# Sliding-window scores in one VectorE instruction per head, and waits stated once, in a hybrid decoder layer

## The diff under test

Stage `sc` on VectorE: the mask's addition, the maximum, the scaling and the minimum with the sink become one `tensor_tensor_reduce` per head, which writes -(scores) x rq + mask back to the bank (the sign sits in the key gain, the mask is now +BIG) and leaves its minimum with -sink in `negm`. Stage `P` on ScalarE: the exponentials take scale -1.0 and start at `mx`; the sink's exponential comes after them and waits for its own value `es`. The planner's durations of the two stages become 1.2 us each, so all orders are planned anew. On every engine `e.wait_ge` becomes `passed.wait_ge`, which leaves out a wait for a value that this engine has already waited for on that semaphore.

```diff
+class Passed:
+    def __init__(self, e):
+        self.e, self.reached = e, {}
+    def wait_ge(self, sem, value):
+        if value > self.reached.get(sem.name, 0):
+            self.e.wait_ge(sem, value)
+            self.reached[sem.name] = value
...
-            s('DVE', 'sc', 2.1, pe('sc', c, hp), act('qa2', c))
-            s('ACT', 'P', 1.4, dve('sc', c, hp))
+            s('DVE', 'sc', 1.2, pe('sc', c, hp), act('qa2', c))
+            s('ACT', 'P', 1.2, dve('sc', c, hp))
...
             elif k == 'P':
-                e.wait_ge(*dve.at('mx', c, hp))
                 if hp or c > FULL:
-                    e.wait_ge(*pe.at('PT', *((c, hp - 1) if hp else (c - 1, 3))))
-                own()
-                e.activation(esnk[:, 2 * hp:2 * hp + 2], esnk[:, 2 * hp:2 * hp + 2], AF.Exp)
+                    passed.wait_ge(*pe.at('PT', *((c, hp - 1) if hp else (c - 1, 3))))
+                passed.wait_ge(*dve.at('mx', c, hp))
                 for g_ in range(2):
                     hd = 2 * hp + g_
-                    a = e.activation(Pb[:, g_, :], pb[:, g_ * 256:(g_ + 1) * 256], AF.Exp, bias=negm[:, hd:hd + 1], scale=rq[:, hd:hd + 1])
-                a.then_inc(*act.up('P', c, hp))
+                    e.activation(Pb[:, g_, :], pb[:, g_ * 256:(g_ + 1) * 256], AF.Exp, bias=negm[:, hd:hd + 1], scale=-1.0)
+                passed.wait_ge(*dve.at('es', c, hp))
+                e.activation(esnk[:, 2 * hp:2 * hp + 2], esnk[:, 2 * hp:2 * hp + 2], AF.Exp).then_inc(*act.up('P', c, hp))
...
-                e.scalar_tensor_tensor(gkq[:, :], gkq[:, :], 0.125, gkb[:, :], ALU.mult, ALU.mult)
+                e.scalar_tensor_tensor(gkq[:, :], gkq[:, :], -0.125, gkb[:, :], ALU.mult, ALU.mult)
...
             elif k == 'sc':
-                s3 = ps[:, :].rearrange("p (h n) -> p h n", n=256)
-                tt(s3, s3, swamb[:, 1 if c == FULL else 0, :].unsqueeze(1).to_broadcast([128, 2, 256]), ALU.add).then_inc(*dve.up())
-                own()
-                e.tensor_reduce(mx[:, hs], ps[:, :].rearrange("p (h n) -> p h n", n=256), AX.X, ALU.max).then_inc(*dve.up())
-                own()
-                e.scalar_tensor_tensor(mx[:, hs], mx[:, hs], -1.0, rq[:, hs], ALU.mult, ALU.mult).then_inc(*dve.up())
-                own()
-                tt(negm[:, hs], mx[:, hs], nsnk[:, hs], ALU.min).then_inc(*dve.up())
-                own()
-                tt(esnk[:, hs], snkb[:, hs], negm[:, hs], ALU.add).then_inc(*dve.up('mx', c, hp))
+                for hd in (2 * hp, 2 * hp + 1):
+                    s_ = ps[:, hd % 2 * 256:(hd % 2 + 1) * 256]
+                    w = e.tensor_tensor_reduce(s_, s_, swamb[:, 1 if c == FULL else 0, :], rq[:, hd:hd + 1], nsnk[:, hd:hd + 1], ALU.add, ALU.min, negm[:, hd:hd + 1])
+                w.then_inc(*dve.up('mx', c, hp))
+                own()
+                tt(esnk[:, hs], snkb[:, hs], negm[:, hs], ALU.add).then_inc(*dve.up('es', c, hp))
...
+    mybir.codegen_inst_isa_subclasses(nc)
```

More of the change, by code:

```diff
@@ L727, in _ @@
     def _(e):
+        passed = Passed(e)
         def xload(q):
@@ L743, in stage @@
                 if fc == 0:
[L745 to L748, removed]
+                    passed.wait_ge(*pe.at('s_OT'))
+                    passed.wait_ge(*act.at('s_yTs'))
+                    passed.wait_ge(*dve.at('s_yTm'))
+                    passed.wait_ge(*d_kv.at(2))
                 if fc >= 3:
-                    e.wait_ge(*act.at('fold', k - 3))
+                    passed.wait_ge(*act.at('fold', k - 3))
                 e.dma_start(out=wst[fc % 3], in_=wout_d[fc * 128:(fc + 1) * 128, :]).then_inc(d_wst[fc % 3].sem, 16)
@@ L878, in _ @@
             elif k == 'xs2':
-                e.wait_ge(*d_xsst.at(1))
-                e.wait_ge(*dve.at('xo', 31, 0))
-                e.wait_ge(*dve.at('xo', 31, 1))
+                passed.wait_ge(*d_xsst.at(1))
+                passed.wait_ge(*dve.at('xo', 31, 0))
+                passed.wait_ge(*dve.at('xo', 31, 1))
                 e.dma_start(out=xs, in_=xs1_d).then_inc(d_xs.sem, 16)
         for s in range(NSLOT):
[L884 to L891, removed]
+            passed.wait_ge(*d_st[s].at(len(range(s, SLOTS, NSLOT))))
+        passed.wait_ge(*d_xsst.at(2))
+        passed.wait_ge(*d_pout.at(5))
+        passed.wait_ge(*d_sstat.at(2))
+        passed.wait_ge(*d_kvold.at(2))
+        passed.wait_ge(*d_kv.at(2))
+        passed.wait_ge(*d_cout[0].at(4))
+        passed.wait_ge(*d_cout[1].at(4))
     @block.gpsimd
     def _(e):
+        passed = Passed(e)
         for it in P.orders['POOL']:
@@ L900, in _ @@
                 if n >= RING:
-                    e.wait_ge(*pe.last(users(n - RING)))
+                    passed.wait_ge(*pe.last(users(n - RING)))
                 if n in AFTER:
-                    e.wait_ge(*d_x[AFTER[n]].at(1))
+                    passed.wait_ge(*d_x[AFTER[n]].at(1))
                 e.dma_start(out=ring[:, n % RING, :], in_=by_pass(p, wgu1_d, wgux_d, wgu2_d)[j]).then_inc(d_w[n % RING].sem, 16)
@@ L929, in _ @@
                 m = it[1]
-                e.wait_ge(*d_rows.at(1))
+                passed.wait_ge(*d_rows.at(1))
                 for q in range(m - NSLOT + 1, m + 1):
-                    e.wait_ge(*d_st[q % NSLOT].at(q // NSLOT + 1))
+                    passed.wait_ge(*d_st[q % NSLOT].at(q // NSLOT + 1))
                 if m < FULL + 2:
-                    e.wait_ge(*dve.at('hn', m - 2))
+                    passed.wait_ge(*dve.at('hn', m - 2))
                 elif m == FULL + 2:
-                    e.wait_ge(*pe.last(('u', 1, 21, t) for t in range(len(tiles(1)))))
+                    passed.wait_ge(*pe.last(('u', 1, 21, t) for t in range(len(tiles(1)))))
                 else:
-                    e.wait_ge(*d_mst[xbuf(m)].at(xuse(m)))
+                    passed.wait_ge(*d_mst[xbuf(m)].at(xuse(m)))
                 e.indirect_dma_start(out=xmb(m), out_offset=None, in_=y_d[0:(m + 1) * 128, :],
@@ L1002, in _ @@
                 nt, nj = rows(p, i), len(GROUPS[gi])
-                e.wait_ge(*dve.last([('mul', p, j, t_) for j in GROUPS[gi] for t_ in range(len(tiles(p))) if i in chunks_of(p, t_)]))
+                passed.wait_ge(*dve.last([('mul', p, j, t_) for j in GROUPS[gi] for t_ in range(len(tiles(p))) if i in chunks_of(p, t_)]))
                 take(b, dve, 'acc', p, gi, i, half)
@@ L1119, in _ @@
                 take(b, dve, 'sm', c)
[L1120 to L1124, removed]
+                passed.wait_ge(*dve.at('SwT', c))
+                passed.wait_ge(*dve.at('wendb', c))
+                passed.wait_ge(*dve.at('nTb', c - 1))
+                passed.wait_ge(*act.at('qT', c))
+                passed.wait_ge(*act.at('kM', c))
                 wendb = SC[c % 2][:, 44:46].bitcast(BF16)
@@ L1283, in _ @@
                 take(b, act, 's_yTs')
-                e.wait_ge(*act.at('s_PTb'))
-                e.wait_ge(*dve.at('s_PnT'))
-                e.wait_ge(*dve.at('s_Vd', 1))
+                passed.wait_ge(*act.at('s_PTb'))
+                passed.wait_ge(*dve.at('s_PnT'))
+                passed.wait_ge(*dve.at('s_Vd', 1))
                 for r in range(NS):
@@ L1294, in _ @@
                 take(b, dve, 's_xs', 1)
-                e.wait_ge(*act.at('s_yTs'))
-                e.wait_ge(*dve.at('s_yTm'))
-                e.wait_ge(*act.at('fold', 15))
+                passed.wait_ge(*act.at('s_yTs'))
+                passed.wait_ge(*dve.at('s_yTm'))
+                passed.wait_ge(*act.at('fold', 15))
                 for fc in range(8):
@@ L1305, in _ @@
     def _(e):
+        passed = Passed(e)
         def own():
-            e.wait_ge(*act.now())
-        e.wait_ge(*dve.at('consts'))
+            passed.wait_ge(*act.now())
+        passed.wait_ge(*dve.at('consts'))
         for it in P.orders['ACT']:
@@ L1369, in _ @@
                 ss, rt, rs = statS[:, 0:1], statS[:, 1:2], statS[:, 2:3]
-                e.wait_ge(*m_landed(c))
+                passed.wait_ge(*m_landed(c))
                 if c:
-                    e.wait_ge(*pe.at('tp', c - 1))
-                    e.wait_ge(*dve.at('hn', c - 1))
+                    passed.wait_ge(*pe.at('tp', c - 1))
+                    passed.wait_ge(*dve.at('hn', c - 1))
                 else:
-                    e.wait_ge(*dve.at('mixbeg'))
+                    passed.wait_ge(*dve.at('mixbeg'))
                 own()
@@ L1442, in _ @@
                 c = it[1]
-                e.wait_ge(*pe.at('D', c))
+                passed.wait_ge(*pe.at('D', c))
                 if c == FULL:
-                    e.wait_ge(*act.at('fold', 15))
-                e.wait_ge(*dve.at('cp', c))
+                    passed.wait_ge(*act.at('fold', 15))
+                passed.wait_ge(*dve.at('cp', c))
                 if c > FULL:
-                    e.wait_ge(*dve.at('SwT', c - 1))
-                    e.wait_ge(*dve.at('ssh', c - 1))
+                    passed.wait_ge(*dve.at('SwT', c - 1))
+                    passed.wait_ge(*dve.at('ssh', c - 1))
```

(56 more changed lines are left out.)

427 lines of the change are left out of this document (211 added, 216 removed).

## The program it belongs to

```python
def sink_softmax(s, sink):
    mx = jnp.maximum(jnp.max(s, axis=-1, keepdims=True), sink)
    p = jnp.exp(s - mx)
    return p / (jnp.sum(p, axis=-1, keepdims=True) + jnp.exp(sink - mx))

s = jnp.einsum('bnqkgd,bnskd->bnkgqs', qb, k_band) * (dh ** -0.5)   # 128 queries x 256 keys
s = jnp.where(mask, s, -jnp.inf)          # causal, and at most 128 back
p = sink_softmax(s, sink)
o = jnp.einsum('bnkgqs,bnskd->bnqkgd', p, v_band)
```

## Where the time went without the edit

| | before |
|---|---|
| median of 3 runs | 1933.82 us (1930.09 to 1941.19) |
| profiled execution, its own time | 1936.13 us |
| its span, slowest of 8 cores | 1934.6 us |
| TensorE matmul busy | 1807.0 us, 93% |
| VectorE busy | 1282.7 us, 66% |
| ScalarE busy | 1060.8 us, 55% |
| chain that ended last | TensorE 72%, VectorE 12%, ScalarE 6%, issue 5%, DMA 4% |

### Its profile

How to read it: one execution, slowest core, us unless ns; L and a number is a source line. 1 busy time by engine, 2 the same in 40 slices (tenths; PEclk the granted TensorE clock), 3 DMA queues, 4 the chain that set the end, 5 groups by cost and what they waited for, 6 DMA issues and landing times.

```text
span 1934.6 us, 44898 instructions; the slowest of 8 cores (1915.7 to 1934.6 us)
## 1 busy us (share of the span) xinstructions
PE 1807.0 (93%) x12882; PEld 1065.4 (55%) x12882; DVE 1282.7 (66%) x3234; ACT 1060.8 (55%) x2350; POOL 171.5 (9%) x270
## 2 busy tenths in 40 slices
PE   4999998998999999999999998999999899999998
PEld 3556554443445555655665665666655565665554
DVE  4442357877975777775687776687765777765444
ACT  5531146542245776755766766666755676564332
POOL 1001000000000100011110100100001000011110
PEclk9999998999998999999999999999999999999999
DMA  9955484355478543645643635634548465277554
GB/s 226 209 134 96 69 211 103 85 108 105 104 160 236 143 96 84 137 96 147 141 86 75 116 77 127 149 72 102 97 94 174 75 127 107 69 141 141 88 99 120
DMA packets 90642, 233.35 MB, mean 121 GB/s; under 512 B 8660, under 2 KB 30472, under 8 KB 89192
## 3 DMA queue, kind: packets, MB, share of 16 engines
q0 software_dynamic: 48048, 137.56, 40.9%
q1 hardware_dynamic: 42360, 92.93, 15.0%
HBM read 313.41 MB, written 45.65 MB: 186 GB/s over the span
## 4 chain that ended last, share of the span: by engine, by line
PE 72%; DVE 12%; ACT 6%; issue 5%; DMA 4%; DVEq 1%; ACTq 0%; SPq 0%
PE ps L1012 19%; PE ps L991 17%; PE ps L998 16%; PE ps L960 8%; PE ps L1191 4%; PE ps L966 2%; DMA sb_xr<-xin 2%; DVE sb_sg L1614 1%; DVE sb_scal L1614 1%; DVE sb_scal L1880 1%; DMA sb_wout<-sC 1%; DVE ps L1614 1%; DVE sb_actb L1614 1%; DVE sb_xr L1669 1%; PE ps L1165 1%
## 5 line engine op out<-in xcount | busy, mean ns | idle before, releaser
L991 PE MATMUL ps<-sb_hT,sb_ring 128*128 128x320 bf16 (+5 forms) x2640 | 474.3, 323 | 19.1 <-DVE sb_sg L1614 9.8
L998 PE MATMUL ps<-sb_hT,sb_ring 128*128 128x320 bf16 (+5 forms) x2640 | 469.5, 321 | 7.5 <-DVE sb_sg L1614 5.9
L1012 PE MATMUL ps<-sb_ring,sb_actb 128*128 128x512 bf16 x1892 | 435.8, 382 | 14.4 <-DVE sb_actb L1614 8.8
L991 PEld LDWEIGHTS ps<-sb_hT,sb_ring 128*128 128x128 bf16 x2640 | 252.8, 99 | 172.4 <-issue 31.4
L998 PEld LDWEIGHTS ps<-sb_hT,sb_ring 128*128 128x128 bf16 x2640 | 253.5, 98 | 158.2 <-issue 13.5
L1347 ACT ACTIVATE sb_sg<-ps 128x320 f32<-128x320 f32 (+5 forms) x276 | 132.7, 481 | 314.2 <-PE ps L991 239.4
L1012 PEld LDWEIGHTS ps<-sb_ring,sb_actb 128*128 128x128 bf16 x1892 | 180.4, 98 | 222.8 <-issue 27.9
L1669 DVE SCALAR_TENSOR_TENSOR sb_xr<-ps,sb_xr 128x512 f32<-128x512 f32 x344 | 230.9, 687 | 92.5 <-PE ps L1012 89.2
L1614 DVE TENSOR_TENSOR sb_actb<-sb_sg,ps 128x320 bf16<-128x320 f32 (+4 forms) x330 | 176.8, 537 | 119.8 <-PE ps L998 83.9
L1614 DVE TENSOR_TENSOR sb_sg<-sb_sg,ps 128x320 f32<-128x320 f32 (+5 forms) x276 | 148.2, 538 | 127.9 <-ACT sb_sg L1351 122.5
L960 PE MATMUL ps<-sb_win,sb_mix 128*128 128x512 bf16 (+1 forms) x1024 | 224.2, 365 | 5.4 <-DVE sb_mix L1614 3.7
(11 more groups left out here) (283 smaller groups left out, 2031.6 us busy)
## 6 DMA issues: line engine op xcount, KB each, us to landing
sb_ring<-wgu POOLq DMA_DIRECT2D x110, 512.0 KB, 7.3
sb_ring<-wd POOLq DMA_DIRECT2D x55, 512.0 KB, 8.5
sb_ring<-wgux POOLq DMA_DIRECT2D x44, 512.0 KB, 6.8
y<-sb_xr SPq DMA_DIRECT2D x43, 512.0 KB, 6.6
sb_mix<-win SPq DMA_DIRECT2D x8, 1426.0 KB, 15.0
sb_xr<-xin SPq DMA_DIRECT2D x22, 512.0 KB, 15.9
sb_ring<-wdx POOLq DMA_DIRECT2D x22, 512.0 KB, 6.6
x<-sb_xm SPq DMA_DIRECT2D x14, 512.0 KB, 3.0
```

What stands on the lines that cost most here:

```text
L991: m = e.matmul(ps[:, 0:w], wgu(p, j)[:, 0, dc, :], hTv(p)[:, dc, t0:t0 + w], start=dc == 0, stop=dc == 7)
L998: m = e.matmul(ps[:, 0:w], wgu(p, j)[:, 1, dc, :], hTv(p)[:, dc, t0:t0 + w], start=dc == 0, stop=dc == 7)
L1012: m = e.matmul(ps[0:nt, :], actv[:, jl, i * 128:i * 128 + nt], wd(p, gi, jl)[:, half * 512:(half + 1) * 512], start=jl == 0, stop=jl == nj ...
```

## Measured

Change in run time: -2.8%.

The changed kernel takes 1880.3 us (1879.1 to 1883.7) against 1934.4 us in the same comparison: ratio 0.972, 95% interval 0.969 to 0.975.

The account below looks back on a forecast made before the run. TensorE was taken to bound the kernel, busy 1807.0 of 1934.6 us. Taking 71 us off VectorE would return 16 of TensorE's 64 idle us; with the new order uncertain, 14 us was taken: 1920 us, range 1904 to 1935.

Parts of the forecast that it names:

- the first cause: Score stage on VectorE: shorter fused work lowers its load from 72% to about 66%, so TensorE waits less.
- The fused stage takes 71 us off VectorE: Score stage, 84 pairs of heads: 1710 ns against 860 each, 0.85 us less, 71 us over the kernel.
- the neighbours' durations: VectorE operations of 292 ns for 128 columns and 696 for 512, giving 430 ns for 256.
- Three gaps for ordered steps: VectorE's score stage: three ordered steps fewer per pair of heads, about 0.1 us of idle time each.
- A quarter of TensorE's 64 idle us comes back, 16 us: Sliding-attention stretch, 650 to 1800 us: lower VectorE load cuts TensorE's 64 idle us by a quarter, 16 us.
- queueing rule: Waiting behind other VectorE work goes as load over free share, falling from 2.5 to 1.9, a quarter.
- the granted clock gives little: TensorE between 650 and 1800 us: the granted clock is 0.99 there, so little can come from it.
- ScalarE loses almost nothing: Stage `P`: the same two exponentials of 552 ns stay; the sink's one moves off the way to them.
- The skipped waits are nearly free, since TensorE's sequencer runs ahead: Redundant waits: leaving them out gains nearly nothing, as TensorE's sequencer leads its matmuls; waits that end last remain.
- The new order can add or lose some microseconds: Order of work planned anew with the shorter stages: some microseconds either way.
- The strongest way to slower: Fused instruction takes some 850 ns, VectorE gains nothing, plan's 1.2 us stalls TensorE: 1945 us; slower had chance 0.09.

## Looking back

### Why the prediction was wrong

The forecast was 1920 us, 14 us faster, with 1904 to 1935 as range; measured were 1880.3 us, 54 us faster. The direction and the first cause were right; the size was a quarter of the real one, and one of the two causes had been put at nothing.

**Main cause.** The larger part was won by the fused score stage: with it alone, in the old order and with every wait kept, the kernel takes 0.984 of the time before (1904 against some 1935 us, 31 us). The second cause is the waits left out: alone they give 0.989 (1916 us, 21 us), and on top of the fused stage in the new order 26 us (1906 to 1880). Together 0.973, measured for the whole change 0.972. With every wait kept, the changed kernel takes 1906 us, inside the range; leaving them out took it below.

**"The fused stage takes 71 us off VectorE": mechanism right, too large.** The estimate was 430 ns for one fused instruction by the neighbours' durations. It takes 548 ns in the trace and follows its neighbour at 0.47 us, and VectorE's busy time fell by 50 us with the fused stage alone (1282.7 to 1232.7) and by 54 in the whole change. Three gaps for ordered steps went besides, as forecast, and the stage shrank from 2.27 to 1.34 us.

**"A quarter of TensorE's 64 idle us comes back, 16 us": mis-sized, the first failing step.** The forecast turned load into time by a queueing rule: 16 us for 71 us of load, 0.22 us for each us. When a useless reduction put 52 us of VectorE work back behind the fused stage, the kernel lost 21 us, 0.40 us for each (0.2 to 0.6 by the intervals, and a little less if the gap ahead of each reduction is counted as load). The fused stage alone gave 31 us for 50 us of VectorE's busy time. Between 650 and 1800 us TensorE's idle time fell by 32 us. And the 64 idle us were not all that could come back: TensorE's busy time for the same 12882 matmuls fell as well, from 1807.0 to 1786.0 us. The forecast's "the granted clock gives little" holds: on two cores with the same clock of 0.989, before and after, busy time fell from 1802.2 to 1784.6 us, with 300 ns for the mean matmul on both. The matmuls start closer together, so busy time had contained hold-ups that the forecast counted as work; what caused those was not told apart.

**"ScalarE loses almost nothing": wrong, with an effect on the time that stays open.** The exponentials' scale was a per-partition value from memory and became a constant; they fell from 552 to 468 ns, 84 ns each (every one of the 168 took at least 546 ns before and at most 502 after), and ScalarE's busy time from 1060.8 to 1039.9 us with the fused stage alone. The Trainium skill, ScalarE: Activation LUTs, section What ACT_TABLE_LOAD costs, states that each pointer operand of an activation adds about 93 ns; the 84 ns here agree with it nearly. With VectorE's load put back, 10 us of gain remained; how much of it is this, how much the shorter way to the exponentials and how much the gaps on VectorE that were not put back stays open.

**"The skipped waits are nearly free, since TensorE's sequencer runs ahead": wrong, the second failing step.** TensorE's queue did not hide its waits, and it is not the only queue with such waits. With the waits left out on TensorE alone the kernel took 0.996 (some 8 us), on ScalarE and VectorE alone 0.994 (some 11 us), on all 0.989. A passed wait took 0.07 us at the one place of the chain that was followed, and 4895 were gone; whether lighter loading of instructions has a part in the gain stays open. The profile's page had a hint of them before the change: 44898 instructions, where its engines' computing ones are 12882 weight loads, 12882 matmuls, 3234, 2350 and 270, together 31618; 13280 others remained, of which the 4895 were a part, and the forecast does not ask what they were. The Trainium skill, Perfetto Trace Analysis, section Identifying Dependency Chains, says that an instruction which waits on several engines may have semaphore instructions put ahead of it; the runs agree so far as waits stand here as instructions of their own: 4895 fewer with computing unchanged.

**"The new order can add or lose some microseconds": right where it was used.** With the fused stage it changed nothing (1905.5 and 1906.9 us against 1904.0). With the old five instructions it cost 32 us (1968.9 us, 1.017), since it counts on a stage of 1.2 us that takes 2.27.

**The strongest way to slower did not occur.** It had the fused instruction pass over its data twice, 850 ns; the trace shows 548.

### What to carry to other kernels

When an engine is 72% busy and its products gate a nearly saturated one, a microsecond off it can be worth some 0.4 us, as it was here, much more than its 12% of the chain suggests; measure that exchange rate by putting a known useless instruction in. Compare the page's instruction count with the computing instructions: part of a large rest is waits (4895 of 13280 here could go), and leaving out those that are already implied gained some 8 us on TensorE and 11 us on ScalarE and VectorE. Do not take the idle time of the bounding engine as all that can be won, since its busy time can contain hold-ups too. A planner's durations are part of the kernel: an order made for a stage of 1.2 us cost 1.7% while the stage took 2.27, so the two are changed together or not at all.

### What was not expected of the hardware

- A wait whose value had long been reached took 0.07 us of VectorE's sequencer at the one place followed; leaving out 4895 of them, spread over the engines, gave 21 us of 1935.
- A fused elementwise operation with minimum over 128x256 from PSUM took 548 ns, with a separate accumulator read of 141 ns that ran beside the next instruction; two in a row took 1.08 us, against 2 x 0.69 us for the addition and the maximum over 128x512 with a gap of 0.10 us between them.
- A constant in place of a per-partition scale took 84 ns off an activation of 128x256.
- TensorE's busy time for the same matmuls fell by 21 us when it waited less. At the same granted clock of 0.989 it fell by 17.6 us, with the mean matmul at 300 ns before and after.
